# Asking for the second token block's attention and convolution rows before the first block's gate products

**Profile.** How to read it: one execution, slowest core, us unless ns; L and a number is a source line. 1 busy time by engine, 2 the same in 40 slices (tenths; PEclk the granted TensorE clock), 3 DMA queues, 4 the chain that set the end, 5 groups by cost and what they waited for, 6 DMA issues and landing times.

```text
span 3258.0 us, 53900 instructions; the slowest of 8 cores (3232.4 to 3258.0 us)
## 1 busy us (share of the span) xinstructions
PE 3096.5 (95%) x18688; PEld 1504.3 (46%) x18688; DVE 1550.1 (48%) x2459; ACT 946.6 (29%) x1248; POOL 1169.3 (36%) x857
## 2 busy tenths in 40 slices
PE   7998999998888859999999999999999999999998
PEld 3443555555444434444444444444444444444443
DVE  2333665665878753443444343434433434444333
ACT  1111776787667621111111111111111111111210
POOL 2655200001555532443433424424434344244230
PEclk9999999999999979999999999999999999999999
DMA  9668688889986565435435434353354344443532
GB/s 192 120 124 161 166 199 202 206 203 211 212 190 164 172 132 171 140 97 181 143 107 172 136 126 158 109 173 133 104 175 144 112 166 131 137 152 99 176 114 72
DMA packets 366262, 495.33 MB, mean 152 GB/s; under 512 B 174256, under 2 KB 290992, under 8 KB 363568
## 3 DMA queue, kind: packets, MB, share of 16 engines
q1 hardware_dynamic: 228224, 355.81, 34.7%
q0 software_dynamic: 55168, 83.38, 14.2%
q10 hardware_dynamic: 82608, 52.71, 6.7%
HBM read 437.29 MB, written 99.61 MB: 165 GB/s over the span
## 4 chain that ended last, share of the span: by engine, by line
PE 84%; DMA 6%; DVE 4%; issue 3%; ACT 3%; SPq 1%; POOL 0%; ACTq 0%; DVEq 0%; POOLq 0%
PE ps L885 37%; PE ps L897 19%; PE ps L928 12%; PE ps L858 7%; PE ps L986 4%; DMA a_Vt<-vs 4%; PE ps L925 2%; PE ps L956 2%; ACT a_PT L1093 1%; DVE a_PT L1357 1%; DMA a_win<-w_in 1%; DVE a_acc L1367 1%; DVE a_At L1377 0%; SPq L1599 0%; DMA a_Y<-ys 0%
## 5 line engine op out<-in xcount | busy, mean ns | idle before, releaser
L928 PE MATMUL ps<-a_xT,a_win 128*128 128x512 bf16 x2624 | 612.1, 384 | 70.2 <-DVE a_gsave L1326 17.4
L885 PE MATMUL ps<-c_x1T,a_win 128*128 128x512 bf16 (+1 forms) x2816 | 622.9, 378 | 0.0
L885 PE MATMUL ps<-c_x1T,c_wr 128*128 128x512 bf16 (+1 forms) x2784 | 613.9, 377 | 0.0
L1028 ACT ACTIVATE c_sg<-ps 128x512 f32<-128x512 f32 x352 | 210.2, 598 | 1260.2 <-PE ps L885 1259.8
L1218 DVE TENSOR_TENSOR c_hTlo<-ps,c_sg 128x512 bf16<-128x512 f32 x320 | 221.0, 691 | 746.3 <-PE ps L885 724.2
L1093 ACT ACTIVATE a_PT<-ps 128x1024 bf16<-128x1024 f32 x384 | 386.6, 1024 | 184.6 <-PE ps L956 162.8
L885 PEld LDWEIGHTS ps<-c_x1T,a_win 128*128 128x128 bf16 x2816 | 274.3, 98 | 328.5 <-issue 3.3
L885 PEld LDWEIGHTS ps<-c_x1T,c_wr 128*128 128x128 bf16 x2784 | 270.5, 98 | 323.1
L928 PEld LDWEIGHTS ps<-a_xT,a_win 128*128 128x128 bf16 x2624 | 251.3, 99 | 363.4 <-issue 110.3
L1357 DVE TENSOR_TENSOR a_PT<-a_PT,a_et 128x1024 bf16<-128x1024 bf16 x384 | 298.6, 785 | 206.7 <-ACT a_PT L1093 204.9
L1441 POOL TENSOR_TENSOR c_sc<-c_sc,mhalf 128x1 f32<-128x1 f32 x128 | 78.9, 617 | 829.7 <-DVE c_sc L1135 829.1
(11 more groups left out here) (131 smaller groups left out, 2991.9 us busy)
## 6 DMA issues: line engine op xcount, KB each, us to landing
a_win<-wgu SPq DMA_DIRECT2D x176, 512.0 KB, 3.4
c_wr<-wgu SPq DMA_DIRECT2D x174, 512.0 KB, 3.4
a_Vt<-vs SPq DMA_DIRECT2D x256, 192.0 KB, 4.4
yo<-c_ob POOLq DMA_DIRECT2D x63, 512.0 KB, 3.9
a_xT<-xt POOLq DMA_DIRECT2D x25, 1024.0 KB, 15.8
a_Kp<-ks ACTq DMA_DIRECT2D x16, 1024.0 KB, 10.8
a_Vt<-vs SPq DMA_DIRECT2D x64, 240.0 KB, 5.7
vs<-a_vst SPq DMA_DIRECT2D x72, 192.0 KB, 6.9
```

The costliest lines, as they stand in the source:

```text
L885: mm = e.matmul(pp[u][:, g, cols], lhsT=wr[wr_slot(gi)][:, g, k, :], rhs=x1T[:, k, cols], start=k == 0, stop=k == 7, skip_group_check=True)
L928: mm = e.matmul(bank(b)[:, 0:6 if i < 0 else 512], lhsT=win[:, cb, k, j * 128:(j + 1) * 128], rhs=rhs, start=k == 0, stop=k == 7, skip_gro ...
L1028: e.activation(out=sg[f % 2][:], in_=pp[u][:, 0, :], func=AF.Silu).then_inc(s_sg, 1)
```

**Starting point.**

| | us |
|---|---|
| times of three runs | 3254.84, 3719.34, 3622.3 |
| median | 3622.3 |
| span of the profiled execution (its own time is not among the data) | 3258.0 |
| spans of its eight cores | 3232.4 to 3258.0 |

**Task.**

```python
def _layer(x, w_in, conv_w, g_attn, g_conv, w_o, ln1_g, ln1_b, w_gate, w_up, w_down, ln2_g, ln2_b):
    p = x @ w_in                                                   # (B,S,IN_WIDTH)
    ...
    attn = _mixed_dilated_attention(q, k, v).reshape(B, S, A)
    conv = _short_conv(u, gate_b, gate_c, conv_w)
    mix = jnp.concatenate([_rmsnorm(attn, g_attn), _rmsnorm(conv, g_conv)], axis=-1) @ w_o
    x = _layernorm(ALPHA * x + mix, ln1_g, ln1_b)
    ffn = (jax.nn.silu(x @ w_gate) * (x @ w_up)) @ w_down
    x = _layernorm(ALPHA * x + ffn, ln2_g, ln2_b)
    return x
```

**Patch.** The steps `al` and `sq` of block 1 move. Before, they stood at weight tiles 1 and 4 of block 0, that is behind the four `gu3` parts. Now they stand behind the last transpose of block 0 and ahead of the first `gu3`. On the SP queue the A and Y loads of block 1 so come before the load of weight tile 6 instead of after it; on ScalarE the square of A comes before the first Silu; on Pool the square of Y comes before the loads of `w_down` pairs 6 and 7. Blocks 2 to 15 keep their order, and no guard, buffer or size changes.

```diff
--- before.py
+++ after.py
@@ -475,6 +475,8 @@
                 tl.append(("ap1", 0, tt))
             tl.append(("cast", 0, tt))
             tl.append(("tr", 0, tt))
+        tl.append(("al", 1))
+        tl.append(("sq", 1))
         for f in range(NSPLIT):
             self.take("gu", 0, f)
             tl.append(("gu3", 0, f))
@@ -486,11 +488,11 @@
                 if tb == 0 and f % 2 == 0 and 2 <= f <= 10:
                     tl.append(("wdl", 5 + f // 2))
                 if nxt:
-                    if f == 1:
+                    if f == 1 and tb:
                         tl.append(("al", tb + 1))
                     if f in (3, 5, 7):
                         tl.append(("xl2", tb + 1, (f - 3) // 2))
-                    if f == 4:
+                    if f == 4 and tb:
                         tl.append(("sq", tb + 1))
                     if f == 6:
                         self.ssq(tb + 1)
```

**Predicted.** The prediction took TensorE's wait on block 1's late Y load and Pool's square as the bound: 9.88 + 2.43 = 12.3 us off 3254.84 gives 3242.5, taken as 3243 us, range 3228 to 3258.

**Outcome.** New time over old: 0.9967, so close to no change.

| | before | after |
|---|---|---|
| median of six runs, us | 3415.39 | 3247.45 |
| lowest, us | 3254.84 | 3241.6 |
| span of the profiled execution, us (its own time is known for after: 3251.66) | 3258.0 | 3250.0 |
| ratio of after to before, 95% interval | | 0.9967 [0.9954, 0.998] |

The medians can't be set beside each other, because three of the six runs of before and one of after were disturbed (3570 us and more; in the one of after one die's granted clock was 0.85 to 0.86), and the ratio leaves those out. It means a gain of 0.33% of some 3257 us, which is 10.7 us, with an interval of 6.5 to 15.0 us.

A forecast was written before the change was run, and what follows sets the result against it.

The forecast's parts named there:

- a late load: Block 1's Y load, issued at 1205.56 and 14.10 us long; TensorE's 9.88 us wait after weight tile 5 goes.
- the two weight tiles behind the wait: Behind TensorE's wait: 9.50 us at granted clock 0.72 where others take 7.07, so 2.43 us goes too.
- The terms of the sum: TensorE's wait for Y's square, 9.88 us, plus the slow-clock tile behind it, 2.43 us: 12.3 us saved.
- the base that the gain was taken from: Whole run: 12.3 us taken from 3254.84 us gives 3242.5, stated as 3243, beside the lowest time of before.
- the next weight tiles: Behind the sums of squares: landed by about 1221, in time for a seventh tile ending at 1221.8.
- the relief of 1 MB: Next weight tiles lose 1 MB of loads ahead of them; no us given for it.
- The feared collision: Early loads hold up x1's transposes, and Pool's square and weight issues collide with the rest; over 12.3 us given back.
- The strongest counter-case: Loads delay x1's transposes (third: 3.04 us) before the gate products, Pool work collides; time 3260 us, no separate chance given.

**Where the prediction was right, and which of its steps failed.**

**The main cause.** The prediction said that TensorE stands for a late load, and that the change takes this wait away; that held. In the kernel before, the A and Y loads of the second block were issued behind the first freed weight slot (Y at 1205.56 us on the slowest core) and travelled together with weight tiles, `w_down` and x rows. Y took 14.1 us, its square on Pool 3.6, and TensorE, which needs it for the sums of squares, stood 9.88 us. Moved ahead of the gate products, Y was issued at 1182.8 and took 5.4 us, the square was over at 1195.8, and the sums of squares began at 1218.35 behind no wait. From the first gate product to the first down product the slowest core needed 88.9 us instead of 102.3, and the mean core 89.0 instead of 100.7. With the loads moved alone and the squares left in place the mean was 89.5; with the squares moved alone it was 100.6. The place of the loads in the list of steps is the cause.

**What the wait cost beyond itself.** The prediction added 2.43 us for the two weight tiles behind the wait, which ran at a granted clock of 0.72 after TensorE had stood (the mean of 10 us that has matmuls at both levels, 1.2 and 2.4 GHz). They went from 9.50 to 7.07 us, as said. Another 0.87 us came from the first gate products (13.05 to 12.18 us for 64). There fewer matmuls ran at the lower clock after TensorE's pause of 20 us. How many do varies from core to core before the change too (their median duration is 326 to 502 ns), so nothing shows that it is an effect of the change. 9.88, 2.43 and 0.87 make 13.2 of the 13.4 us on this core.

**The terms of the sum.** 12.3 us was predicted, taken from one core. By the ratio of 0.9967 the time fell by 10.7 us (interval 6.5 to 15.0), and the median of 3247.45 us after the change lies in the range of 3228 to 3258 around 3243. Across the eight cores the wait before was 7.5 to 12.0 us, mean 9.0, so the core that was read stood somewhat above the mean. The time as a whole has scatter that the change does not touch: the latest core's first gate product started at 1190.4 us in the profile of before, at 1195.9 in that of after, and at 1189.5 and 1196.6 with two edits that act only behind it (the sums of squares two tiles later, the loads two tiles later). Such steps of some us are as large as half of the gain.

**The first step that failed: the base that the gain was taken from.** The prediction subtracted 12.3 us from 3254.84 us, the lowest of three times of before, and gave the result, 3243, as its time. The other two were 3719.34 and 3622.3 us, so the median was 3622.3. Read beside it, a forecast of 3243 claims 379 us, and the sum has terms for 12.3 only. What the change moves is a ratio: 0.9967 was measured, a gain of 0.33%. The sum amounts to 0.9962, and the forecast should have been stated so, for any base. The lowest time was also a low base by itself: of all six times of before, the three under 3300 us have a mean of 3257.0, and of fourteen later ones ten lie between 3258.5 and 3263.1.

**The second step that failed: the next weight tiles were not in time.** The prediction said that weights which land near 1221 us suffice, since the seventh tile ends at 1221.8. It took the 7.07 us of 32 matmuls for one tile, but that is two: a tile is 16 matmuls, about 3.5 us. Without the wait, the tile behind the sums (tile 6, counted from 0) would have ended near 1213.9 + 0.8 + 3.5 = 1218.2 us. The weights of tile 7 were issued at 1207.11 in the kernel before and took 13.8 us, so they landed at 1220.9. The load in the kernel before and after the change, core 5 (length and time of its issue, then the time to landing):

```profile
L1528 SPq DMA_DIRECT2D a_win<-wgu x1: 657/657/657, 1207.1 to 1207.1; - x1
DMA to landing us min/median/max: 13.8/13.8/13.8
```

```profile
L1530 SPq DMA_DIRECT2D a_win<-wgu x1: 332/332/332, 1209.9 to 1209.9; - x1
DMA to landing us min/median/max: 4.6/4.6/4.6
```

So there was a second wait of at least 2.7 us hidden under the first. The run that left the loads in place and moved only the sums of squares two tiles back uncovered it: TensorE stood up to 5.3 us for those weights, the stretch was 93.6 us on the mean and up to 97.3, and the time hardly moved (ratio 0.9992, interval 0.9981 to 1.0002). After the change the same weights landed 4.6 us after their issue, and both waits are gone. Why they are so much faster was not isolated. Two things changed at once: A and Y (1 MB) no longer stand ahead of them, and the first `w_down` load, which was issued 1.7 us ahead of them before, is now issued just behind. With the squares moved alone, A and Y stood ahead and `w_down` behind, and the weights took 9.2 us, between the two. The prediction named the relief of 1 MB only in passing, with no term for it. Without it the mean core would have kept up to 4.6 of the 11.6 us, as in the run with the later sums. That the sum of 12.3 us came out near the measured gain is to this extent luck.

**The feared collision.** The strongest counter-case was that the early loads would hold up the transposes of x1, or that Pool's square and its weight issues would collide with the rest. The third transpose took 3.07 us against 3.04, with the loads issued some 10 us earlier. A collision did take place at another spot: the first step of DVE (VectorE) for x1 of the fourth token tile was stretched from 1.28 to 4.47 us while Pool squared Y, on all eight cores. Its transpose then left 3.7 us after the first gate product instead of 0.5, but it was first needed 12 us after that product, and TensorE did not wait for it.

**What to carry to other kernels.**

When a wait on a load is found, look at what else stands behind that load in its queue before pricing the cure: moving the consumer back takes away one wait and uncovers the next, while moving the load to a quiet stretch ahead can take both. Where the first block has a buffer free earlier than the later ones, as here, ask whether its load can be issued at once and not at the step where the steady state has it. State a forecast as a ratio if the times of before are far apart. And to judge a change of a third of a per cent, time the stretch between two instructions around it on all cores (89.0 against 100.7 us here, with 0.2 us of scatter after the change and 5.2 before); the whole span has several us of scatter from parts that were not touched.

**What the hardware showed beyond the forecast.**

- While Pool multiplied two SBUF operands (1192.18 to 1195.78 us), a DVE scalar-tensor-tensor that began at 1192.39 took 4.47 us and ended about 1.1 us after Pool (4.47 to 4.48 us on all eight cores). With Pool idle beside it, it took 1.28 us. The Trainium skill, "SBUF — State Buffer", section "Who interferes with whom", says that a DVE instruction with two SBUF inputs contends with a GpSimd instruction that reads SBUF, and that the contention is an exclusive lock. The trace agrees: the DVE instruction had two SBUF inputs, and of its 4.47 us only 1.1 lie behind Pool's end, a little less than it takes alone.
- The same 512 KB load of Y took 5.4 us at a DMA share of 0.47 (1170 to 1190 us), and 14.1 us when it was one of ten loads of that size issued between 1204.4 and 1210.3. A weight tile issued among them took 13.8 us, and 4.6 us with A and Y out of the way and the first `w_down` load behind it.
